# FFN gate and up products as three 256-column matmuls each, with the FFN's rows moved by 128 bytes

## Chip, cores and metric

The kernel runs on one core of a Trainium2 chip. The time is the device time of one execution in microseconds; 856.22 us is the median of three runs before the change (856.12 to 857.07).

## What is computed

A block of four mixers (pool, latent attention, conformer convolution, short convolution), then two layers of a mixer and a feed-forward network (FFN), on 256 rows of 1024 columns in float32. The part that the change touches, for each of the two layers:

```python
FFN_HIDDEN = 2816
def swiglu_ffn(x, w_gu, w_down):
    gate, up = jnp.split(x @ w_gu, 2, axis=-1)       # x: 256 x 1024, w_gu: 1024 x 5632
    return (jax.nn.silu(gate) * up) @ w_down         # w_down: 2816 x 1024
...
x = layer_norm_2(DEEPNORM_ALPHA * x + y, ln_g[i, 0], ln_b[i, 0])          # y: the mixer's output
x = layer_norm_2(DEEPNORM_ALPHA * x + swiglu_ffn(x, ffn_w_gu[i], ffn_w_down[i]), ln_g[i, 1], ln_b[i, 1])
```

## The kernel before

The order of the work is written out by hand, engine by engine, and engines wait for one another on semaphores. Weights come in slots of 512 KB (128 partitions x 1024 float32), one DMA each on SyncE's queue, into a ring of nine (`RING`). ScalarE rounds a slot to `w_hi` (L1293), VectorE writes the rest of the rounding to `w_lo` (L1730, over the landed data), both up to six slots ahead of TensorE (`lead`). A product in full precision is then three products of rounded numbers: high by high, high by low, low by high. The activations are kept in the same two parts, transposed, in one buffer `x_parts`: eight chunks of 128 model columns for the high part, then eight for the low part, each chunk 320 floats (`PITCH`, 1280 bytes) with its 256 rows from float 16 (`META`) on.

Addresses matter for what follows, modulo 256 bytes and per partition. The ring starts at 128 (an assertion says so) and so does every 128-column block of weights or is 512 bytes further; `x_parts` starts at 0, so the rows at `META` start at 64. `ffn_lo` is the low part moved by `FFN_PAD` (16 floats), at 128; it is used for the inputs of the two FFNs (tags `x2`, `x4`). `h_hi` and `h_lo`, the FFN's hidden values, start at 128.

A matmul has a stationary operand, which is loaded as weights into the array (128 columns), and a moving one, which streams through it. The stages that matter here:

- `t_slot` (through `t_stage`): weights are stationary, the rows move; outputs come transposed. For each of two output blocks and four chunks, three matmuls of 256 columns (`exact`, L618 to L620). With `x_hi` from its first column it is 272 columns (16 rows in front).
- `wide_slot` (through `wide_stage`): the same outputs with two matmuls. `with_both` (L656) streams the high rows and then the low rows, 512 columns, against the high weights, through a view that steps from one part to the other (`x_pair`); `with_high` (L660) streams the high rows against the low weights. A bank then holds two half sums.
- `n_first`, `n_slots`, the down stage: rows (or hidden values) are stationary, 512 columns of weights move. The first four slots of an FFN (gates 0 and 1) run in `n_first`: L738 and L739 on the high rows, L741 on the low rows.

An FFN's gate and up stage has 44 slots a layer: four in `n_first`, two in `wide_stage` (up 0), the transposes of gates 0 and 1 (L1146), 34 in `wide_stage` (up 1 to gate and up 9), four in `t_stage` (gate and up 10, `LAST_H`). Two slots make one output of 256 hidden columns (`gate1_5`, say) in one of two pairs of PSUM banks, `acc[:, pair]`, taken in turn; TensorE opens a pair when its last reader has raised `evacuated`. For a wide output VectorE adds the two half sums (`both_parts`, L2373, into `gate_sum` or `up_sum`) and raises `evacuated`; ScalarE takes the Silu of `gate_sum` (L1630, raises `h_gated`), VectorE multiplies (L2399, raises `hidden_ready`), ScalarE rounds to `h_hi` (L1640), VectorE writes `h_lo` (L1738). For output 10 ScalarE's Silu and VectorE's product read PSUM themselves. The down stage follows, which streams `w_down` under `h_hi` and `h_lo`.

Of the kernel before, what the change touches and what calls it, by code (L numbers as in the profile page):

```python
# [25 lines left out]
P = 128  # L26
# [17 lines left out]
FCH = FFN // P  # L44
LAST_H = FFN // 256 - 1
HD = 128
# [146 lines left out]
PITCH = 320  # L193
FFN_PAD = 16


def hybrid_stack(nc, d, out):
    with ExitStack() as ctx:
# [27 lines left out]
        xt_hi, xt_lo = plane(META, ROWS), plane(KC * PITCH + META, ROWS)  # L226
        ffn_lo = plane(KC * PITCH + META + FFN_PAD, ROWS)

        def low(tag):
            return ffn_lo if tag in ("x2", "x4") else xt_lo  # L230

        def x_pair(k):
            return bass.AP(planes, k * PITCH + META, [[2 * KC * PITCH, P], [KC * PITCH + FFN_PAD, 2], [1, ROWS]])

# [136 lines left out]
        h_gate = place("h_gate", [2, ROWS])  # L371
        gate_sum = place("gate_sum", [2, ROWS])
        up_sum = place("up_sum", [2, ROWS])
        hidden = place("hidden", [2, ROWS])
# [33 lines left out]
        def sem(name):  # L408
# [10 lines left out]
            "conv_done", "cum_ready", "e_ready", "end_ready", "exp_done", "gain_loaded", "gain_scaled", "gg0_ready",  # L419
            "gg1_ready", "gk_cleared", "gk_loaded", "glu_ready", "h_gated", "h_rounded", "hidden_ready", "h_split", "heads_done", "intra_ready",  # L420
            "k_spread", "ke_ready", "ki_ready", "kr_roped", "kv_normed", "la_abs", "la_log", "m_added", "m_exp",
# [183 lines left out]
        def _(pe):  # L605
# [38 lines left out]

            def wide_slot(sl, p, half):

                ready(sl)
                hi = w_hi[:, sl.ring(), :].rearrange("p (c n) -> p c n", c=4)
                lo = w_lo[:, sl.ring(), :].rearrange("p (c n) -> p c n", c=4)
                for b in range(2):  # L650
                    for c in range(4):
                        k = half * 4 + c
                        cols = slice(b * P, b * P + P)

                        def with_both():
                            return pe.matmul(acc[:, p, b, :].rearrange("p (s n) -> p s n", s=2), hi[:, c, cols],  # L656
                                             x_pair(k), start=k == 0, stop=k == KC - 1)

                        def with_high():
                            return pe.matmul(acc[:, p, b, 0:ROWS], lo[:, c, cols], xt_hi[:, k, :], start=False, stop=False)  # L660

                        if k == 0:
                            with_both()
                            mm = with_high()
                        else:
                            with_high()
                            mm = with_both()
                mm.then_inc(weights_used, 1)

            def wide_stage(first, count, out0):  # L670

                for sl in slots(first, count):
                    o = out0 + sl.index // 2
                    if sl.index % 2 == 0:
                        open_out(OUTS[o])
                    wide_slot(sl, o % 2, sl.index % 2)

            def first_slots(turn):
# [30 lines left out]
            def n_first(stage, name, tag):  # L709
# [4 lines left out]
                for t in range(TILES):  # L714
                    rows = slice(t * P, t * P + P)
                    for part in range(2):
                        for j in range(2):
# [5 lines left out]
                            for q in (2 * j, 2 * j + 1):  # L723
# [10 lines left out]
                                for c in range(2):  # L734
                                    k, cols = q * 2 + c, slice(c * 512, c * 512 + 512)
                                    dst = acc[:, pair(name), t, :]
                                    if part == 0:
                                        pe.matmul(dst, xt_hi[:, k, rows], w_hi[:, sl.ring(), cols], start=k == 0, stop=False)  # L738
                                        pe.matmul(dst, xt_hi[:, k, rows], w_lo[:, sl.ring(), cols], start=False, stop=False)  # L739
# [534 lines left out]
        def _(act):  # L1274
# [219 lines left out]
            def round_rows(tag, u):  # L1494

                t, lo, n = TURNED[u]
                name = "%s_%d" % (tag, u)
                await_full(act, name)
                nc.scalar.copy(xt_hi[:, lo:lo + n, t * P:t * P + P], bank(name)[:, 0:n * P]  # L1499
                               .rearrange("p (c r) -> p c r", c=n)).then_inc(s["x_rounded"], 1)  # L1500
# [110 lines left out]
            def swiglu(layer):  # L1611
                tag = "gu%d" % layer
                for sl in slots(FIRST[tag], COUNT[tag]):
# [11 lines left out]
                    if sl.index >= 8 and sl.index % 4 == 1:  # L1625
                        b = sl.index // 4
                        gate = "gate%d_%d" % (layer, b)
                        if b < LAST_H:
                            await_out(act, gate)
                            nc.scalar.activation(h_gate[:], gate_sum[:], ACT.Silu).then_inc(s["h_gated"], 1)  # L1630
                        else:
                            slot_done(act, tag, sl.index)
                            copy_out(h_gate[:], out_t(gate), gate, ACT.Silu)
                    if sl.index in (5, 7) or sl.index >= 8 and sl.index % 4 == 3:

                        if b < LAST_H:
                            act.wait_ge(s["hidden_ready"], layer * (FCH // 2 - 1) + b + 1)
                        else:
                            await_out(act, "up%d_%d" % (layer, b))
                        nc.scalar.copy(halves(h_hi, b), hidden[:]).then_inc(s["h_rounded"], 1)  # L1640
# [67 lines left out]
        def _(dve):  # L1708
# [423 lines left out]
            def rest_rows(tag, u):  # L2132
# [4 lines left out]
                read(rest(low(tag)[:, lo:lo + n, t * P:t * P + P], bank(name)[:, 0:n * P].rearrange("p (c r) -> p c r", c=n),  # L2137
                          xt_hi[:, lo:lo + n, t * P:t * P + P]), name)

# [229 lines left out]

            def both_parts(dst, name):  # L2370

                parts = acc[:, pair(name), :, :].rearrange("p b (s n) -> p b n s", s=2)
                taken(nc.vector.tensor_reduce(dst[:], parts, AX.X, ALU.add), name)  # L2373

            def swiglu(layer):
                tag = "gu%d" % layer
                for sl in slots(FIRST[tag], COUNT[tag]):
                    lead(sl)
                    if sl.index >= 8 and sl.index % 4 == 1 and sl.index // 4 < LAST_H:
                        slot_done(dve, tag, sl.index)  # L2380
                        both_parts(gate_sum, "gate%d_%d" % (layer, sl.index // 4))
                    if sl.index in (5, 7) or sl.index >= 8 and sl.index % 4 == 3:
                        b = sl.index // 4 if sl.index >= 8 else sl.index // 2 - 2
                        slot_done(dve, tag, sl.index)
                        up = "up%d_%d" % (layer, b)
                        wide = b < LAST_H
                        if wide:
                            both_parts(up_sum, up)
                        if b < 2:
                            await_read(dve, "gt%d_%d" % (layer, b))  # L2390
                        elif wide:
                            dve.wait_ge(s["h_gated"], layer * (LAST_H - 2) + b - 1)
# [4 lines left out]
                        if wide:  # L2397
                            await_out(dve, up)
                            nc.vector.tensor_tensor(hidden[:], h_gate[:], up_sum[:], ALU.mult).then_inc(s["hidden_ready"], 1)  # L2399
                        else:  # L2400
                            taken(nc.vector.tensor_tensor(hidden[:], h_gate[:], out_t(up), ALU.mult), up)
                        dve.wait_ge(s["h_rounded"], layer * (FCH // 2) + b + 1)
# [58 lines left out]
        def _(pool):  # L2461
# [71 lines left out]
            def rest_tile0(tag):  # L2533

                for j in range(2):
                    await_read(pool, "%s_%d" % (tag, j))
                    nc.gpsimd.tensor_tensor(low(tag)[:, 4 * j:4 * j + 4, 0:P], y[:, 0, j * 512:j * 512 + 512]  # L2537
                                            .rearrange("p (c r) -> p c r", c=4), xt_hi[:, 4 * j:4 * j + 4, 0:P].bitcast(F32),
                                            ALU.subtract).then_inc(s["x_rest"], 1)
# [76 lines left out]
```

## Time and profile before

| | |
|---|---|
| median of three runs | 856.22 us |
| the profiled execution | 855.29 us |
| its span, first to last instruction | 853.5 us |
| TensorE busy, matmul records | 841.4 us, 5390 |
| VectorE, ScalarE, GpSimd busy | 630.3, 426.9, 79.5 us |
| granted TensorE clock, mean | 0.998 |

A row of the timeline holds the start of an instruction, how long it lasted, its engine and line, what it wrote and read, and how many it stands for. Matmuls overlap: the next one starts long before the last one's end, and their ends are modelled. The time that one takes from the engine is therefore the distance between starts. A stretch's row gives the busy time of each engine in it with the number of records; a few records are missing in the trace, so the numbers of matmuls that are divided by come from the code.

### The profile page before, as it was taken

Reading aid. Unit: us, or ns where it says so; the run is one execution under the profiler, and the core shown is the slowest. Engines: PE = TensorE matmul, PEld = TensorE weight load, DVE = VectorE, ACT = ScalarE, POOL = GpSimd, SP = SyncE. Lnnn points to the kernel's source line nnn. Section 1 sums busy time; section 2 is a strip of 40 time slices with the busy share of each in tenths; the row PEclk is TensorE's granted clock in tenths of the full one; section 3 lists DMA queues with packets and bytes.
Section 4 is the critical chain, followed back from the end, with each engine's and each line's share of the span. In section 5 each row is a group of like instructions: output and inputs, shape, how many; then the busy total and the mean of one; then the engine's idle time right before and its main releaser. Section 6 shows DMA issues by size and latency. Waiting matters only on the chain.

```text
span 853.5 us, 13053 instructions
## 1 busy us (share of the span) xinstructions
PE 841.4 (99%) x5390; PEld 749.8 (88%) x5390; DVE 630.3 (74%) x880; ACT 426.9 (50%) x613; POOL 79.5 (9%) x82
## 2 busy tenths in 40 slices
PE   9999999999999999999999999999999999999995
PEld 7998999998988987878888988889988888889885
DVE  6899957788686776787777764678978777778436
ACT  6646554456755863444444443256554544445320
POOL 0440100122003001020000000021101100000000
PEclk9999999999999999999999999999999999999999
DMA  9963776663357752467656555486545666565531
GB/s 286 289 182 94 210 206 185 188 182 124 116 153 230 226 173 84 140 204 240 187 184 196 189 187 192 132 274 199 171 138 157 221 190 197 183 191 193 183 115 50
DMA packets 121989, 154.46 MB, mean 181 GB/s; under 512 B 11663, under 2 KB 98090, under 8 KB 121930
## 3 DMA queue, kind: packets, MB, share of 16 engines
q1 hardware_dynamic: 119978, 148.23, 57.0%
q0 software_dynamic: 1872, 5.26, 1.8%
q8 instruction: 43, 0.70, 0.3%
q14 instruction: 16, 0.13, 0.0%
q10 hardware_dynamic: 80, 0.13, 0.0%
HBM read 151.48 MB, written 1.05 MB: 179 GB/s over the span
## 4 chain that ended last, share of the span: by engine, by line
PE 94%; DVE 4%; DMA 1%; issue 0%; ACT 0%; SPq 0%; DVEq 0%
PE acc L618 19%; PE acc L620 19%; PE acc L619 19%; PE acc L656 16%; PE acc L660 8%; PE acc L741 1%; PE acc L738 1%; PE acc L739 1%; DVE w_lo L1730 1%; PE misc L819 1%; PE acc L689 1%; PE misc L877 1%; DMA x<-in_x 1%; PE misc L1103 0%; PE misc L1080 0%
## 5 line engine op out<-in xcount | busy, mean ns | idle before, releaser
L1730 DVE TENSOR_TENSOR w_lo<-staged,w_hi 128x1024 fp32r<-128x1024 f32 (+1 forms) x274 | 334.0, 1240 | 129.9 <-ACT w_hi L1293 129.2
L1293 ACT CAST w_hi<-staged 128x1024 fp32r<-128x1024 f32 (+1 forms) x274 | 278.4, 1044 | 93.0 <-DMA staged<-in_ffn_w_down 44.7
L618 PE MATMUL acc<-x_parts,w_hi 128*128 128x256 f32 (+2 forms) x712 | 201.7, 283 | 0.6 <-DVE y_gated L1990 0.6
L619 PE MATMUL acc<-x_parts,w_hi 128*128 128x256 f32 (+2 forms) x712 | 198.1, 278 | 0.0
L620 PE MATMUL acc<-x_parts,w_lo 128*128 128x256 f32 (+2 forms) x712 | 198.0, 278 | 0.0
L656 PE MATMUL acc<-x_parts,w_hi 128*128 128x512 f32 x576 | 195.8, 393 | 0.0
L660 PE MATMUL acc<-x_parts,w_lo 128*128 128x256 f32 x576 | 149.5, 280 | 0.0
L618 PEld LDWEIGHTS acc<-x_parts,w_hi 128*128 128x128 f32 x712 | 133.9, 188 | 2.3 <-issue 1.0
L619 PEld LDWEIGHTS acc<-x_parts,w_hi 128*128 128x128 f32 x712 | 133.8, 188 | 0.7 <-issue 0.2
L620 PEld LDWEIGHTS acc<-x_parts,w_lo 128*128 128x128 f32 x712 | 133.8, 188 | 0.0
L656 PEld LDWEIGHTS acc<-x_parts,w_hi 128*128 128x128 f32 x576 | 103.7, 188 | 18.3
L660 PEld LDWEIGHTS acc<-x_parts,w_lo 128*128 128x128 f32 x576 | 108.2, 188 | 5.9
L618 PE MATMUL acc<-w_hi,h_hi 128*128 128x512 f32 (+1 forms) x176 | 66.4, 377 | 0.0
L619 PE MATMUL acc<-w_lo,h_hi 128*128 128x512 f32 (+1 forms) x176 | 66.3, 377 | 0.0
L620 PE MATMUL acc<-w_hi,h_lo 128*128 128x512 f32 (+1 forms) x176 | 66.2, 376 | 0.0
L1640 ACT CAST h_hi<-hidden 128x512 fp32r<-128x512 f32 x22 | 13.6, 620 | 69.7 <-DVE hidden L2399 64.9
L620 PEld LDWEIGHTS acc<-w_hi,h_lo 128*128 128x128 f32 x176 | 33.1, 188 | 6.2
L618 PEld LDWEIGHTS acc<-w_hi,h_hi 128*128 128x128 f32 x176 | 33.1, 188 | 6.1
L619 PEld LDWEIGHTS acc<-w_lo,h_hi 128*128 128x128 f32 x176 | 33.1, 188 | 6.0
L2537 POOL TENSOR_TENSOR x_parts<-y,x_parts 128x512 fp32r<-128x512 f32 x8 | 10.4, 1299 | 267.8 <-ACT y L1503 267.8
L1499 ACT CAST x_parts<-misc 128x512 fp32r<-128x512 f32 (+1 forms) x20 | 9.6, 503 | 47.1 <-PE misc L819 47.1
L1630 ACT ACTIVATE h_gate<-gate_sum 128x512 f32<-128x512 f32 x16 | 10.1, 632 | 41.8 <-DVE gate_sum L2373 41.8
(395 smaller groups left out, 1252.8 us busy)
## 6 DMA issues: line engine op xcount, KB each, us to landing
staged<-in_ffn_w_gu SPq DMA_DIRECT2D x88, 512.0 KB, 3.6
staged<-in_w_in SPq DMA_DIRECT2D x58, 512.0 KB, 3.8
staged<-in_ffn_w_down SPq DMA_DIRECT2D x44, 512.0 KB, 3.3
staged<-in_gla_w_in SPq DMA_DIRECT2D x24, 512.0 KB, 4.4
staged<-in_moba_w_in SPq DMA_DIRECT2D x24, 512.0 KB, 3.9
staged<-in_w_o SPq DMA_DIRECT2D x8, 512.0 KB, 3.9
staged<-in_gla_w_out SPq DMA_DIRECT2D x8, 512.0 KB, 3.9
staged<-in_moba_w_out SPq DMA_DIRECT2D x8, 512.0 KB, 3.8
```

The lines of the kernel that those rows point to most:

```text
L618: pe.matmul(dst, st_hi, mv_hi, start=start, stop=False)
L619: pe.matmul(dst, st_hi, mv_lo, start=False, stop=False)
L620: return pe.matmul(dst, st_lo, mv_hi, start=False, stop=stop)
L656: return pe.matmul(acc[:, p, b, :].rearrange("p (s n) -> p s n", s=2), hi[:, c, cols], x_pair(k), start=k == 0, stop=k == KC - 1)
L660: return pe.matmul(acc[:, p, b, 0:ROWS], lo[:, c, cols], xt_hi[:, k, :], start=False, stop=False)
L689: mm = pe.matmul(acc[:, pair("z0"), b, 0:KEYS], st[:, c, b * P:b * P + P], mv[:, k, :], start=k == 0 and st is hi and mv is x_hi, stop=k = ...
L1293: nc.scalar.copy(hi, raw).then_inc(rounded, 1)
L1499: nc.scalar.copy(xt_hi[:, lo:lo + n, t * P:t * P + P], bank(name)[:, 0:n * P] .rearrange("p (c r) -> p c r", c=n)).then_inc(s["x_rounded"], 1)
L1630: nc.scalar.activation(h_gate[:], gate_sum[:], ACT.Silu).then_inc(s["h_gated"], 1)
L1640: nc.scalar.copy(halves(h_hi, b), hidden[:]).then_inc(s["h_rounded"], 1)
L1730: nc.vector.tensor_tensor(lo, raw, hi, ALU.subtract).then_inc(split, 1)
L2537: nc.gpsimd.tensor_tensor(low(tag)[:, 4 * j:4 * j + 4, 0:P], y[:, 0, j * 512:j * 512 + 512] .rearrange("p (c r) -> p c r", c=4), xt_hi[:, ...
```

## The change

All FFN outputs after `n_first` go through `t_stage`, three matmuls of 256 columns for each chunk and block; `wide_slot`, `wide_stage`, `x_pair`, the sums of halves with their two buffers and the semaphores `h_gated` and `hidden_ready` go away. Silu and product read PSUM for every output as they did for the last one. The FFN's inputs, both parts, now start at float 48 of each chunk (`FFN_AT`), byte 192 modulo 256, instead of 64 for the high and 128 for the low part. Everything that writes or reads the tags `x2` and `x4` follows (`high`, `low`). The stages between, with tags `x1` and `x3`, keep their place.

```diff
-FFN_PAD = 16
+FFN_AT = META + 32
...
-        ffn_lo = plane(KC * PITCH + META + FFN_PAD, ROWS)
+        ffn_hi, ffn_lo = plane(FFN_AT, ROWS), plane(KC * PITCH + FFN_AT, ROWS)
+
+        def high(tag):
+            return ffn_hi if tag in ("x2", "x4") else xt_hi
...
-        def x_pair(k):
-            return bass.AP(planes, k * PITCH + META, [[2 * KC * PITCH, P], [KC * PITCH + FFN_PAD, 2], [1, ROWS]])
...
-                                        pe.matmul(dst, xt_hi[:, k, rows], w_hi[:, sl.ring(), cols], start=k == 0, stop=False)
+                                        pe.matmul(dst, high(tag)[:, k, rows], w_hi[:, sl.ring(), cols], start=k == 0, stop=False)
...
-                wide_stage(FIRST[tag] + 4, 2, OUT["up%d_0" % layer])
+                t_stage(FIRST[tag] + 4, 2, OUT["up%d_0" % layer], ffn_hi, ffn_lo)
...
-                wide_stage(FIRST[tag] + 6, COUNT[tag] - 10, OUT["up%d_1" % layer])
-                t_stage(FIRST[tag] + COUNT[tag] - 4, 4, OUT["gate%d_%d" % (layer, LAST_H)], xt_hi, ffn_lo)
+                t_stage(FIRST[tag] + 6, COUNT[tag] - 6, OUT["up%d_1" % layer], ffn_hi, ffn_lo)
...
-                        if b < LAST_H:
-                            await_out(act, gate)
-                            nc.scalar.activation(h_gate[:], gate_sum[:], ACT.Silu).then_inc(s["h_gated"], 1)
-                        else:
-                            slot_done(act, tag, sl.index)
-                            copy_out(h_gate[:], out_t(gate), gate, ACT.Silu)
+                        slot_done(act, tag, sl.index)
+                        copy_out(h_gate[:], out_t(gate), gate, ACT.Silu)
...
-                        slot_done(dve, tag, sl.index)
-                        both_parts(gate_sum, "gate%d_%d" % (layer, sl.index // 4))
...
-                        if wide:
-                            both_parts(up_sum, up)
...
+                        taken(nc.vector.tensor_tensor(hidden[:], h_gate[:], out_t(up), ALU.mult), up)
```

VectorE in the middle of a layer's gate and up stage, one gate and up output, before (`w_lo` rows are weight splits of later slots, `acc` is PSUM):

```order
L1730 TENSOR_TENSOR w_lo<-staged,w_hi 128x1024 [waits rounded] x2
L2373 TENSOR_REDUCE gate_sum<-acc 128x512 [waits weights_used]
L1730 TENSOR_TENSOR w_lo<-staged,w_hi 128x1024 [waits rounded] x2
L2373 TENSOR_REDUCE up_sum<-acc 128x512 [waits weights_used]
L2399 TENSOR_TENSOR hidden<-h_gate,up_sum 128x512 [waits evacuated0,h_split,h_gated]
L1738 TENSOR_TENSOR h_lo<-hidden,h_hi 128x512 [waits h_rounded]
```

and the same output now:

```order
L1685 TENSOR_TENSOR w_lo<-staged,w_hi 128x1024 [waits rounded] x4
L2339 TENSOR_TENSOR hidden<-h_gate,acc 128x512 [waits h_split,evacuated1,weights_used]
L1693 TENSOR_TENSOR h_lo<-hidden,h_hi 128x512 [waits h_rounded]
```

Both sums are gone, four splits run together, and the product waits for the Silu through the semaphore of the gate's bank pair (`evacuated1`) and for the up slots themselves (`weights_used`).

ScalarE at the same place, before (`w_hi` rows are the rounding of later slots):

```order
L1630 ACTIVATE h_gate<-gate_sum 128x512 [waits evacuated1]
L1293 CAST w_hi<-staged 128x1024 [waits landed2]
L1293 CAST w_hi<-staged 128x1024 [waits landed3]
L1640 CAST h_hi<-hidden 128x512 [waits hidden_ready]
```

and now:

```order
L1263 ACTIVATE h_gate<-acc 128x512 [waits weights_used]
L1256 CAST w_hi<-staged 128x1024 [waits landed2]
L1256 CAST w_hi<-staged 128x1024 [waits landed3]
L1595 CAST h_hi<-hidden 128x512 [waits evacuated0]
```

The order is the same; the Silu waits for TensorE's slot instead of VectorE's sum, and it is now what raises `evacuated1`.

## Rows read from the trace of the kernel before

**Rows 1.** The page: busy times, granted clock by slices, chain that ended last.

```profile
PE 841.4 (99%) x5390; PEld 749.8 (88%) x5390; DVE 630.3 (74%) x880; ACT 426.9 (50%) x613; POOL 79.5 (9%) x82
...
PEclk9999999999999999999999999999999999999999
...
PE 94%; DVE 4%; DMA 1%; issue 0%; ACT 0%; SPq 0%; DVEq 0%
```

**Rows 2.** Groups by line and shape: count | busy us, mean ns | idle before.

```profile
L656 PE MATMUL acc<-x_parts,w_hi 128*128 128x512 f32 x576 | 195.8, 393 | 0.0
...
L660 PE MATMUL acc<-x_parts,w_lo 128*128 128x256 f32 x576 | 149.5, 280 | 0.0
...
L2373 DVE TENSOR_REDUCE up_sum<-acc 128x512 f32<-128x1024 f32 x20 | 24.3, 1216 | 0.0
L2373 DVE TENSOR_REDUCE gate_sum<-acc 128x512 f32<-128x1024 f32 x16 | 19.5, 1217 | 0.0
```

**Rows 3.** Stretches: from:to us, length, busy (records), clock, DMA share, GB/s.

```profile
388.02:482.63 94.61, 94.61 (x548) 1.00 0.63 196
482.63:494.07 11.44, 11.44 (x98) 1.00 0.57 188
677.72:772.34 94.62, 94.62 (x547) 1.00 0.62 196
772.34:783.78 11.44, 11.44 (x97) 1.00 0.58 185
```

**Rows 4.** All waits of TensorE between 370 and 500 us: total us, times, longest.

```profile
PE misc L819 <- DVE x L2212: 0.5, 1, 0.5
```

**Rows 5.** Timeline (start us, us, line, what, count), z to pool gates: 118 triples between.

```profile
98.50 0.28 PE L618 MATMUL acc<-x_parts,w_hi 128*128 128x256 f32 x1
...
138.62 0.28 PE L618 MATMUL acc<-x_parts,w_hi 128*128 128x256 f32 x1
```

**Rows 6.** Timeline, moba_qk slot after attention scores: 6 triples between.

```profile
591.03 0.28 PE L618 MATMUL acc<-x_parts,w_hi 128*128 128x256 f32 x1
...
593.15 0.28 PE L618 MATMUL acc<-x_parts,w_hi 128*128 128x256 f32 x1
```

**Rows 7.** Timeline, end of the second down stage, 256 columns: 21 between.

```profile
839.04 0.28 PE L618 MATMUL acc<-w_hi,h_hi 128*128 128x256 f32 x1
...
841.56 0.28 PE L618 MATMUL acc<-w_hi,h_hi 128*128 128x256 f32 x1
```

**Rows 8.** Timeline, first z blocks, 272 columns: 27 triples between.

```profile
34.18 0.29 PE L618 MATMUL acc<-x_parts,w_hi 128*128 128x272 f32 x1
...
44.44 0.29 PE L618 MATMUL acc<-x_parts,w_hi 128*128 128x272 f32 x1
```

**Rows 9.** Timeline, second down stage, 512 columns: 15 between.

```profile
828.16 0.39 PE L618 MATMUL acc<-w_hi,h_hi 128*128 128x512 f32 x1
...
831.56 0.39 PE L618 MATMUL acc<-w_hi,h_hi 128*128 128x512 f32 x1
```

**Rows 10.** Timeline, gla_v1, weights moving: 21 between.

```profile
298.63 0.39 PE L618 MATMUL acc<-w_hi,x_parts 128*128 128x512 f32 x1
...
303.44 0.39 PE L618 MATMUL acc<-w_hi,x_parts 128*128 128x512 f32 x1
```

**Rows 11.** Timeline, two matmuls of a pair and the next, first FFN.

```profile
462.60 0.39 PE L656 MATMUL acc<-x_parts,w_hi 128*128 128x512 f32 x1
462.83 0.28 PE L660 MATMUL acc<-x_parts,w_lo 128*128 128x256 f32 x1
462.95 0.39 PE L656 MATMUL acc<-x_parts,w_hi 128*128 128x512 f32 x1
```

**Rows 12.** Timeline, VectorE and ScalarE in the first FFN: [idle before <-releaser].

```profile
414.17 1.22 DVE L2373 TENSOR_REDUCE gate_sum<-acc 128x512 f32<-128x1024 f32 x1
...
417.02 1.23 DVE L1730 TENSOR_TENSOR w_lo<-staged,w_hi 128x1024 fp32r<-128x1024 f32 x1 [1.63 <-ACT w_hi L1293]
...
415.42 0.63 ACT L1630 ACTIVATE h_gate<-gate_sum 128x512 f32<-128x512 f32 x1 [2.61 <-DVE gate_sum L2373]
```

More of the change, by code:

```diff
@@ L44 @@
 FCH = FFN // P
-LAST_H = FFN // 256 - 1
 HD = 128
@@ L371, in hybrid_stack @@
         h_gate = place("h_gate", [2, ROWS])
-        gate_sum = place("gate_sum", [2, ROWS])
-        up_sum = place("up_sum", [2, ROWS])
         hidden = place("hidden", [2, ROWS])
@@ L643, in t_stage @@
                            first=sl.index % 2 == 0, last=sl.index % 2 == 1)
[L645 to L664, printed above, removed]
-                        else:
[L666 to L676, printed above, removed]
             def first_slots(turn):
@@ L737, in n_first @@
                                     if part == 0:
-                                        pe.matmul(dst, xt_hi[:, k, rows], w_hi[:, sl.ring(), cols], start=k == 0, stop=False)
-                                        pe.matmul(dst, xt_hi[:, k, rows], w_lo[:, sl.ring(), cols], start=False, stop=False)
+                                        pe.matmul(dst, high(tag)[:, k, rows], w_hi[:, sl.ring(), cols], start=k == 0, stop=False)
+                                        pe.matmul(dst, high(tag)[:, k, rows], w_lo[:, sl.ring(), cols], start=False, stop=False)
                                     else:
@@ L1498, in round_rows @@
                 await_full(act, name)
-                nc.scalar.copy(xt_hi[:, lo:lo + n, t * P:t * P + P], bank(name)[:, 0:n * P]
+                nc.scalar.copy(high(tag)[:, lo:lo + n, t * P:t * P + P], bank(name)[:, 0:n * P]
                                .rearrange("p (c r) -> p c r", c=n)).then_inc(s["x_rounded"], 1)
@@ L1627, in swiglu @@
                         gate = "gate%d_%d" % (layer, b)
-                        if b < LAST_H:
-                            await_out(act, gate)
-                            nc.scalar.activation(h_gate[:], gate_sum[:], ACT.Silu).then_inc(s["h_gated"], 1)
-                        else:
-                            slot_done(act, tag, sl.index)
-                            copy_out(h_gate[:], out_t(gate), gate, ACT.Silu)
+                        slot_done(act, tag, sl.index)
+                        copy_out(h_gate[:], out_t(gate), gate, ACT.Silu)
                     if sl.index in (5, 7) or sl.index >= 8 and sl.index % 4 == 3:
[L1636 to L1639, printed above, removed]
+                        await_out(act, "up%d_%d" % (layer, b))
                         nc.scalar.copy(halves(h_hi, b), hidden[:]).then_inc(s["h_rounded"], 1)
@@ L2137, in rest_rows @@
                 read(rest(low(tag)[:, lo:lo + n, t * P:t * P + P], bank(name)[:, 0:n * P].rearrange("p (c r) -> p c r", c=n),
-                          xt_hi[:, lo:lo + n, t * P:t * P + P]), name)
+                          high(tag)[:, lo:lo + n, t * P:t * P + P]), name)
             dve.wait_ge(s["gain_scaled"], 1)
@@ L2368, in _ @@
             out_stage("gla_out", 0)
-            def both_parts(dst, name):
-                parts = acc[:, pair(name), :, :].rearrange("p b (s n) -> p b n s", s=2)
-                taken(nc.vector.tensor_reduce(dst[:], parts, AX.X, ALU.add), name)
             def swiglu(layer):
@@ L2378, in swiglu @@
                     lead(sl)
-                    if sl.index >= 8 and sl.index % 4 == 1 and sl.index // 4 < LAST_H:
-                        slot_done(dve, tag, sl.index)
-                        both_parts(gate_sum, "gate%d_%d" % (layer, sl.index // 4))
                     if sl.index in (5, 7) or sl.index >= 8 and sl.index % 4 == 3:
@@ L2385, in swiglu @@
                         up = "up%d_%d" % (layer, b)
-                        wide = b < LAST_H
-                        if wide:
-                            both_parts(up_sum, up)
                         if b < 2:
                             await_read(dve, "gt%d_%d" % (layer, b))
-                        elif wide:
-                            dve.wait_ge(s["h_gated"], layer * (LAST_H - 2) + b - 1)
                         else:
@@ L2396, in swiglu @@
                             dve.wait_ge(s["h_split"], layer * (FCH // 2) + b)
[L2397 to L2401, printed above, removed]
+                        taken(nc.vector.tensor_tensor(hidden[:], h_gate[:], out_t(up), ALU.mult), up)
                         dve.wait_ge(s["h_rounded"], layer * (FCH // 2) + b + 1)
@@ L2537, in rest_tile0 @@
                     nc.gpsimd.tensor_tensor(low(tag)[:, 4 * j:4 * j + 4, 0:P], y[:, 0, j * 512:j * 512 + 512]
-                                            .rearrange("p (c r) -> p c r", c=4), xt_hi[:, 4 * j:4 * j + 4, 0:P].bitcast(F32),
+                                            .rearrange("p (c r) -> p c r", c=4), high(tag)[:, 4 * j:4 * j + 4, 0:P].bitcast(F32),
                                             ALU.subtract).then_inc(s["x_rest"], 1)
```

2 lines of the change are left out of this document (1 added, 1 removed).

## The prediction

> **What bounds the kernel now.** I read the page first. TensorE is busy for 99% of the span, carries 94% of the chain that ended last, and its granted clock is in the top tenth in every slice, so the upper of its two levels, 2.4 GHz [rows 1]. Then I asked what it waits for between 370 and 500 us, around the first FFN: one wait of 0.5 us ahead of a transpose, none in the gate and up stage; the groups of its two FFN lines have an idle time of 0.0 [rows 2, 4]. So only TensorE's own pace counts there, and a change of that pace goes to the end of the kernel one for one. A busy share can't show it, because matmuls overlap (a 256-column one lasts 0.28 us in the rows, and the next starts 0.11 to 0.12 us after it). I go by the distance from start to start.
>
> The stage is four pieces long. In each layer 272 pairs of one 512-column matmul (L656) and one 256-column matmul (L660) take 94.6 us, 347.8 ns a pair, and then 32 triples of three 256-column matmuls take 11.44 us, 357.5 ns a triple [rows 3]. Ahead of them lie 16 more pairs before the transposes of the first gates. Over both layers that is 576 pairs and 64 triples.
>
> **What a column costs, and what comes on top.** At the same alignment a 512-column matmul starts 226.7 ns after the one before (3.40 us for 15) and a 256-column one 120.0 ns (2.52 us for 21) [rows 7, 9]; the difference gives 0.417 ns a column. So 256 columns are 106.7 ns, 512 are 213.3, and a pair and a triple have the same 768 columns, 320 ns. The change saves no column. It trades two matmuls for three, and moves the address of the rows that stream. All is in the excess over 0.417 ns a column, which hides in the overlap of one matmul's stream with the load of the next one's weights.
>
> That excess depends on where the streamed operand starts, modulo 256 bytes, against the stationary one. The weight ring and h_hi, h_lo start at 128, x_parts at 0 with a pitch of 1280 bytes, and the rows at META add 64. So, streamed minus stationary:
> - 192 (rows at META, and eight triples of u_sc at the same offset): 118 triples in 40.12 us, 340.0 a triple, 113.3 ns a matmul, excess 6.7 [rows 5]. After some interruptions by other matmuls a slot runs at a second pace instead: 6 triples in 2.12 us, 117.8 ns, excess 11.1 [rows 6].
> - 0 (down stage): excess 13.3 at 256 columns, 13.4 at 512 [rows 7, 9].
> - 128 (x_hi from column 0, 272 columns): 27 triples in 10.26 us, 126.7 ns, less 113.3: 13.3 [rows 8].
> - 64 (weights streamed under rows at META, 512 columns): 21 in 4.81 us, 229.0, excess 15.7 [rows 10].
> - L656, which starts at 192 and goes over to 0: 0.23 us to L660 and 0.12 from there, 28 ns of excess for the two together, of which 16 or so are L656's [rows 11].
>
> **The change part by part.** No row has 256 columns at 64, so I bound it. Below: no excess at all, 106.7 ns. Above: the 512-column excess at 64, 15.7, gives 122.4 ns. I take 113.3, what 192 has, because of the pattern above: 0 and 128 have the same excess (13.3), and where 64 and 192 can both be seen, in 512-column matmuls, they lie together too (15.7 and about 16) and apart from 0. If 64 pairs with 192 as 128 pairs with 0, a 256-column matmul at 64 goes at 192's pace.
>
> 1. The 576 pairs become triples at 340.0: 576 x (347.8 - 340.0) = 4.5 us less.
> 2. The 64 triples at the stage's end had one operand at 192 and one at 0; now both are at 64: 64 x (357.5 - 340.0) = 1.1 us less.
> 3. The row-major first stage keeps its matmuls; its stationary rows move, so 64 becomes 192 (32 matmuls a layer) and 0 becomes 192 (16 a layer). With 64 and 192 alike the first are free; the 16 may go from 226.7 to 229: 2 x 16 x 2.3 = 0.07 us more. Nothing.
> 4. VectorE loses 36 sums of the two halves, 43.8 us busy [rows 2], and ScalarE's Silu reads the accumulators itself, when the weights of the gate's second slot are used. Nobody waited for those sums except ScalarE, which was idle ahead of it [rows 12]; TensorE did not. I cost it at nothing. The cover is the pair of accumulators: TensorE comes back to a gate's pair after two slots, 5.4 us, and the Silu takes 0.6. On VectorE the product waits where the sum waited; behind it are the weight splits (1.2 us each, four in 10.9 us), ahead by the same number of slots as before.
> 5. The supply of weights: four slots in 10.9 instead of 11.1 us, 2% more, at DMA shares of 0.6 [rows 3]. Free.
>
> Sum: 4.5 + 1.1 = 5.6 us. The profiled execution took 855.29 us (span 853.5), the median of three runs is 856.22; 5.6 less gives 849.7 for such an execution and **850.6** against the median.
>
> **The rivals.**
> *A, slower: 64 is a bad place for 256 columns as well.* The mechanism is the meeting of the two reads, with the place in every FFN triple, 640 of them. For it: three of the four offsets seen have an excess of 13 or more, 192 alone is low, and at 512 columns 64 is worse than 0. Against it: the grouping above, and L656, which at 192 is as bad as 64 while 256 columns at 192 are good. At 0's 120.0 a triple is 360: 576 x 12.2 + 64 x 2.5 = 7.2 us more, 863.4. At 122.4 it is 367.2: 11.8 us more, 868.0. It decides from 116.2 ns a matmul up, where 640 triples take as long as the 223.2 us of today.
> *B, the second pace.* A layer's 38 slots after the transposes run without an interruption, so whatever pace they fall into holds for 100 us. At 117.8 in both layers: triples of 353.4, 576 x 5.6 - 64 x 4.1 = 3.0 us more, 859.2. One layer at each pace: 1.3 less, 854.9. For it: slots at 192 do so after attention's matmuls [rows 6]. Against: the long stretch at 192, begun after other matmuls too, kept 113.3 [rows 5].
> *C, the two reads don't meet at all.* Then the excess falls below 192's. Without any, 640 triples take 204.8 us, 18.4 less, 837.8; halfway to 113.3 it is 844.2. For it: the rows show that the excess is not fixed. Against: nothing in this trace is below 6.7.
> The Trainium skill (TensorE: Matmul & The Clock Gate, Step-by-step: what each phase is for) says that TensorE reads streamed operand and weights through two independent ports, so that loading the next weights takes nothing from the running matmul; its figure for the start-to-start distance (Back-to-back issue gap), columns over 2.4 GHz plus 2.5 ns, would make a triple 327.5 ns and the kernel 842.6, by the page an estimate. The rows differ with the address (113.3, 117.8, 120.0 at the same 256 columns), so this trace doesn't bear that rule out, and I give C little.
> *D, the change doesn't do what it says* (a new wait of TensorE's for ScalarE or VectorE): 40 gate and up outputs; if each cost 0.2 us, 8 us of the gain would go and it would be slower by 2.4. The cover of 5.4 against 0.6 us speaks against it.
>
> **How the numbers follow.** Forecast (113.3 in both layers) 0.42; C 0.10; one layer at each pace 0.08; B in both 0.13; A at 120 0.17, at 122.4 0.07; D 0.03. Likeliest: 850.6. The range leaves out C and the upper end of A, together with D 0.20: from 848.5 to 864.5. The forecast's own range is 848.5 to 852. About 0.2% (1.7 us) is what a measurement of this kernel can tell from no change. Faster: 0.42 + 0.10 = 0.52. Same (one layer each): 0.08. Slower: 0.13 + 0.17 + 0.07 + 0.03 = 0.40.
>
> **What would show it.** In the changed kernel's timeline the starts of the FFN's 256-column matmuls: 0.113 us apart for the forecast, 0.118 for B, 0.120 or more for A, 0.107 to 0.112 for C; one layer from its transposes to the first down matmul (304 triples) 103.4 us instead of 106.05 for the forecast, 107.4 for B, 109.4 or more for A. Waits of TensorE for ScalarE's h_gate or VectorE's hidden would show D. VectorE's busy time must fall by about 44 us with no effect on the end. The forecast is wrong if the distance at 64 isn't that at 192, since all the rest of it is zeros.

## The result, and the profile after

The changed kernel takes 858.85 us (median of 11 runs, 858.29 to 859.44) where the kernel before took 856.43 (11 runs, 855.82 to 857.29): a ratio of 1.0026, 95% interval 1.0017 to 1.0035. It is slower by 0.26%. The forecast was 850.6, faster. Rival B, the second pace of 117.8 ns in both layers, had given 859.2.

The changed kernel's page (profiled execution 859.10 us, span 857.4), beside [rows 1]:

```profile
PE 844.7 (99%) x5966; PEld 776.8 (91%) x5966; DVE 589.1 (69%) x844; ACT 426.4 (50%) x613; POOL 79.9 (9%) x82
...
PEclk9999999999999999999999999999999999999998
...
PE 94%; DVE 4%; DMA 1%; issue 1%; ACT 0%; SPq 0%; DVEq 0%
```

VectorE gave back 41.2 us of busy time (some 44 were expected) and nothing followed from it; TensorE bounds as before, and its granted clock is in the top tenth in all slices but the last.

The two FFN stretches of the changed kernel, from the first matmul after the transposes to the first down matmul (from:to us, length, TensorE busy (records), clock, DMA share, GB/s), beside [rows 3], whose pieces add to 106.05 and 106.06:

```profile
388.11:495.60 107.49, 107.49 (x915) 1.00 0.62 191
680.08:787.58 107.50, 107.50 (x915) 1.00 0.62 192
```

Each layer is 1.44 us longer. The timeline inside the first stretch, two first matmuls of a triple (L615 is L618 of before) with 30 triples between:

```profile
399.85 0.28 PE L615 MATMUL acc<-x_parts,w_hi 128*128 128x256 f32 x1
...
410.45 0.28 PE L615 MATMUL acc<-x_parts,w_hi 128*128 128x256 f32 x1
```

10.60 us over 30 is 353.3 ns a triple, 117.8 a matmul: the pace of [rows 6], kept for 912 matmuls in either layer, and for the 48 ahead of the transposes too. 304 x 353.3 is 107.4, and the first two starts after the transposes are 0.2 us apart instead of 0.118; the stretch is accounted for.

TensorE's waits of the changed kernel over the first FFN, 370 to 500 us, beside [rows 4], and the product's and the Silu's groups (count | busy us, mean ns | idle before):

```profile
PE misc L783 <- DVE x L2167: 0.4, 1, 0.4
```

```profile
L2339 DVE TENSOR_TENSOR hidden<-h_gate,acc 128x512 f32<-128x512 f32 x22 | 15.1, 686 | 31.8 <-PE acc L617 31.1 <-ACT h_gate L1586 0.7
...
L1263 ACT ACTIVATE h_gate<-acc 128x512 f32<-128x512 f32 x18 | 10.8, 600 | 41.6 <-PE acc L617 41.6
```

The one wait of TensorE is the one of before. Silu and product wait for TensorE's last matmul (L617), TensorE never for them. So no new wait was made, and rival D is out.

Of the 3.9 us between the two profiled spans 2.88 lie in the two stretches and 0.83 between the layers (from 495.60 to 680.08 it is 184.48 us, and from 494.07 to 677.72 in [rows 3] 183.65). Part of that is one wait, in the changed kernel's list of TensorE's waits from 495.6 to 679.3 us, which the list of before doesn't have:

```profile
PE misc L1172 <- issue: 0.5, 1, 0.5
```

No cause for it shows. The medians differ by 2.42 us, less than the spans do, so the part outside the FFN is not the same in every execution.

### The profile page after: what moved, and what is told of

The parts are those of the page before. It is cut to its first block, busy times and chain, and to the rows that moved or that the text cites. A ratio compares the mean times of both kernels' runs of the same rounds, so it can differ in the third digit from the quotient of the medians.

```text
span 857.4 us, 14169 instructions
## 1 busy us (share of the span) xinstructions
PE 844.7 (99%) x5966; PEld 776.8 (91%) x5966; DVE 589.1 (69%) x844; ACT 426.4 (50%) x613; POOL 79.9 (9%) x82
## 4 chain that ended last, share of the span: by engine, by line
PE 94%; DVE 4%; DMA 1%; issue 1%; ACT 0%; SPq 0%; DVEq 0%
PE acc L615 27%; PE acc L616 27%; PE acc L617 27%; PE acc L705 1%; PE acc L702 1%; PE acc L703 1%; DVE w_lo L1685 1%; PE misc L783 1%; PE acc L653 1%; PE misc L841 1%; DMA x<-in_x 1%; PE misc L1067 0%; PE misc L1044 0%; DVE x L2167 0%; PE misc L917 0%
## 5 line engine op out<-in xcount | busy, mean ns | idle before, releaser
L615 PE MATMUL acc<-x_parts,w_hi 128*128 128x256 f32 (+2 forms) x1288 | 362.6, 282 | 0.6 <-DVE y_gated L1945 0.6
L616 PE MATMUL acc<-x_parts,w_hi 128*128 128x256 f32 (+2 forms) x1288 | 359.0, 279 | 0.0
L617 PE MATMUL acc<-x_parts,w_lo 128*128 128x256 f32 (+2 forms) x1288 | 358.7, 278 | 0.0
L615 PEld LDWEIGHTS acc<-x_parts,w_hi 128*128 128x128 f32 x1288 | 242.2, 188 | 2.3 <-issue 1.0
L616 PEld LDWEIGHTS acc<-x_parts,w_hi 128*128 128x128 f32 x1288 | 241.7, 188 | 0.7 <-issue 0.2
L617 PEld LDWEIGHTS acc<-x_parts,w_lo 128*128 128x128 f32 x1288 | 241.8, 188 | 0.0
L615 PE MATMUL acc<-w_hi,h_hi 128*128 128x512 f32 (+1 forms) x176 | 66.4, 377 | 0.0
L617 PE MATMUL acc<-w_hi,h_lo 128*128 128x512 f32 (+1 forms) x176 | 66.2, 376 | 0.0
L615 PEld LDWEIGHTS acc<-w_hi,h_hi 128*128 128x128 f32 x176 | 33.1, 188 | 6.1
L617 PEld LDWEIGHTS acc<-w_hi,h_lo 128*128 128x128 f32 x176 | 33.1, 188 | 6.1
L2339 DVE TENSOR_TENSOR hidden<-h_gate,acc 128x512 f32<-128x512 f32 x22 | 15.1, 686 | 31.8 <-PE acc L617 31.1
L1263 ACT ACTIVATE h_gate<-acc 128x512 f32<-128x512 f32 x18 | 10.8, 600 | 41.6 <-PE acc L617 41.6
L615 PE MATMUL acc<-w_hi,x_parts 128*128 128x512 f32 x64 | 26.0, 407 | 0.0
L702 PE MATMUL acc<-w_hi,x_parts 128*128 128x512 f32 x64 | 25.9, 405 | 0.0
L1693 DVE TENSOR_TENSOR h_lo<-hidden,h_hi 128x512 fp32r<-128x512 f32 x22 | 15.2, 692 | 15.1 <-ACT h_hi L1595 15.1
```

Source lines behind the costliest of these rows:

```text
L615: pe.matmul(dst, st_hi, mv_hi, start=start, stop=False)
L616: pe.matmul(dst, st_hi, mv_lo, start=False, stop=False)
L617: return pe.matmul(dst, st_lo, mv_hi, start=False, stop=stop)
L702: pe.matmul(dst, high(tag)[:, k, rows], w_hi[:, sl.ring(), cols], start=k == 0, stop=False)
L1263: nc.scalar.activation(dst, src, func, **kw).then_inc(evacuated[OUT[name] % 2], 1)
L1693: return nc.vector.tensor_tensor(dst, src, hi.bitcast(F32), ALU.subtract)
```

## The experiments

Three theories stood at the start. Theory 1: the pace belongs to the address of the streamed rows against the weights. Theory 2: there are two paces, and the start of a stretch picks one. Theory 3: the loss is in removed sums and moved waits. "Offset" is streamed minus stationary operand, modulo 256 bytes; the 256 is an assumption that no run varies.

**Rows at offset 192, 0 and 128.** Three copies of the changed kernel that differ in one number:

```
-FFN_AT = META + 32
+FFN_AT = META          # offset 192
+FFN_AT = META + 16     # offset 0
+FFN_AT = META + 48     # offset 128
```

> The changed kernel with the FFN's rows back at float 16 of each chunk, both parts: 192 against the weights modulo 256 bytes instead of 64; everything else as in the changed kernel. Theory 1 (the pace of a 256-column matmul belongs to its offset; 192 has 113.3 ns and 64 has 117.8): 640 triples fall from 353.4 to 340.0 ns, 8.6 us less than the changed kernel, about 850.3 us, starts 0.113 us apart in all four FFN stretches. Theory 2 (there are two paces at either offset, and what runs ahead of a stretch picks one): the FFN stretches begin after the same matmuls as now, so they may stay at 117.8: 858.9 us, or 854.6 with one layer at each. Theory 3 (the loss is not in the pace but in removed sums and moved waits): no change from 858.9.

> The changed kernel with the FFN's rows at float 32: offset 0 against the weights. Theory 1: the down stage's 256-column matmuls at offset 0 start 120.0 ns apart, so triples of 360.0 instead of 353.4: 640 x 6.6 = 4.2 us more, 863.1 us. Theory 2: some stretch stays at 117.8 or goes to 113.3, so 858.9 or less. Theory 3: 858.9.

> The changed kernel with the FFN's rows at float 64: offset 128 against the weights. Theory 1, with the excess of 13.3 ns that 272 columns at offset 128 showed: 120.0 ns a matmul, as at offset 0, 863.1 us. If offsets come in pairs 128 apart (0 with 128, 64 with 192) it is the same number as the kernel with offset 0. Theory 2: 858.9 or less. Theory 3: 858.9.

Measured: 192: 851.58 us, ratio to before 0.9938 (0.9926 to 0.9951). 0: 863.20, 1.0072 (1.0059 to 1.0086). 128: 861.21, 1.0052 (1.0039 to 1.0064). The stretch after the transposes, first with the rows at 192, both layers:

```profile
388.42:491.88 103.46, 103.46 (x915) 1.00 0.63 199
675.34:778.80 103.46, 103.46 (x916) 1.00 0.63 199
```

and two rows of its timeline, 30 triples apart:

```profile
399.74 0.28 PE L615 MATMUL acc<-x_parts,w_hi 128*128 128x256 f32 x1
...
409.94 0.28 PE L615 MATMUL acc<-x_parts,w_hi 128*128 128x256 f32 x1
```

340.0 ns a triple. The same stretch of the first layer at offset 0:

```profile
388.41:497.92 109.51, 109.51 (x916) 1.00 0.61 187
```

and at offset 128:

```profile
388.67:496.98 108.31, 108.31 (x916) 1.00 0.61 189
```

Over 304, without the first start, 360.0 and 356.0 ns a triple. Nothing but an address differs between these kernels, so theory 3 is out: with the same missing sums and the same waits the time goes from 0.6% below before to 0.7% above. At offset 192 the forecast's triple of 340.0 and its layer of 103.4 came out, and offset 0 gave 863.2 where 863.1 was expected. At 128 the time missed the expected 863.1 by 1.9 us, because the long stretches went at 118.7 ns a matmul and not at 0's 120.0. The stretch of 48 ahead of the transposes did go at 120.0 there, in both layers; in the first, two rows of it 14 triples apart:

```profile
382.47 0.28 PE L615 MATMUL acc<-x_parts,w_hi 128*128 128x256 f32 x1
...
387.51 0.28 PE L615 MATMUL acc<-x_parts,w_hi 128*128 128x256 f32 x1
```

5.04 us, 360.0 ns a triple: offset 128 has shown two paces as well.

**Between them: 224 and 160.** `FFN_AT = META + 8` and `META - 8`.

> The changed kernel with the FFN's rows at float 24: offset 224, between 192 (113.3 ns, 851.6 us) and 0 (120.0 ns, 863.2 us). Theory I (the excess changes smoothly with the offset): about 116.7 ns, 857.4 us. Theory II (it is a matter of 64-byte blocks, the address rounded down): as 192, 851.6 us. Theory III (a read that starts inside a 64-byte block costs a further read): 120 ns or worse, 863 us or more.

> The changed kernel with the FFN's rows at float 8: offset 160, between 128 (119.0 ns, 861.2 us) and 192 (113.3 ns, 851.6 us). Theory I (smooth): about 116 ns, 856.4 us. Theory II (64-byte blocks): as 128, 861.2 us. Theory III (starts inside a block are worse than either): over 861 us. If the least excess lies off 192 on this side, below 851.6.

Measured: 860.23 us, 1.0045 (1.0028 to 1.0061), and 861.15 us, 1.0053 (1.0038 to 1.0068). First layer at 224:

```profile
388.30:496.31 108.01, 108.01 (x916) 1.00 0.61 190
```

and at 160:

```profile
388.08:496.39 108.31, 108.31 (x915) 1.00 0.61 190
```

355.0 and 356.0 ns a triple: of the six places tried 192 is the best, and a narrow one. 32 bytes to either side cost 15 and 16 ns a triple, and the smooth theory (857.4, 856.4) failed at both. For 224 all three numbers missed; for 160 the one of 64-byte blocks fits, so none of the three theories holds at both.

**Another start, at 64 and at 192.** One matmul more ahead of each of 40 outputs, 20 a layer (the texts of the added matmuls and of the pauses say 38), of a width that changes from output to output:

```
+                    if mv_hi is ffn_hi and sl.index % 2 == 0:
+                        ready(sl)
+                        w = 16 + o * 22 % 240
+                        pe.matmul(acc[:, o % 2, 0, 0:w], w_hi[:, sl.ring(), 0:P], mv_hi[:, 0, 0:w], start=True, stop=True)
```

> The changed kernel (rows at offset 64) with one more matmul ahead of the first slot of each FFN output of the transposed stages, 38 in all, of 16 to 254 columns, another width for each output; it writes into the accumulator that the output opens anew, so the results stay the same. It shifts the moment at which each stretch of 48 matmuls begins. The added matmuls cost some 60 ns each, 2.3 us. Theory 1 (117.8 belongs to offset 64): every stretch of 48 stays at 117.8 ns, 861 us. Theory 2 (the start picks one of two paces): the stretches fall apart into some at 113.3 and some at 117.8; with half of them at 113.3, 4.3 us less, 857 us.

> The same added matmuls (38, of 16 to 254 columns, ahead of the first slot of each FFN output of the transposed stages, overwritten by the output itself) in the kernel with the FFN's rows at offset 192. At offset 64 all 40 stretches of 48 had stayed at 117.8 ns. Theory 1a (an offset has one pace, and the slow short slots seen at 192 elsewhere are an effect of attention around them): all FFN stretches at 113.3, about 851.6 us plus the 6 us that the added matmuls cost at offset 64, 857.5. Theory 2a (192 has two paces and the start picks, 64 has only the slow one): a part of the stretches at 117.8, each 0.21 us more; at the share of the short slots elsewhere, some 8 of 31, ten of 40, 2 us more: 859.5.

Measured: 864.90 and 861.93 us (one run each). At 64 the 40 added matmuls cost 6.0 us and not 2.3. At 192 it was the share of slow stretches that was under-estimated: 851.2, the same 6.0 and 24 times 0.21 us give 862.2. At 64 all 40 FFN stretches of 48 matmuls went at 117.8 ns. At 192, 16 of them went at 113.3 and 24 at 117.8. So theory 2 holds for 192: there the pace of a stretch changes with its start. At 64 none of 40 starts found the quicker pace.

**A pause ahead of each output.** TensorE waits until its own slot before is through:

```
+                    if mv_hi is ffn_hi and sl.index % 2 == 0:
+                        pe.wait_ge(weights_used, sl.at)
```

> The changed kernel (rows at offset 64) with TensorE waiting, ahead of the first slot of each FFN output of the transposed stages, until its own slot before is through: 38 pauses of some 0.3 us, 11 us more in all. With added matmuls ahead of it each stretch at 64 had started at 117.8 ns; with the ring moved, 4 of 28 stretches at offset 64 went at 113.3 after a pause. If a pause, and not the offset, opens the fast pace, a good part of the 40 stretches goes at 113.3. If offset 64 in the FFN has the slow pace alone, all 40 stay at 117.8; at the share seen with the moved ring, about 6 of 40 are fast.

> The same pauses with the FFN's rows at offset 192. If a fresh start opens the fast pace at 192, all 40 stretches go at 113.3 ns, and the kernel takes 851 us plus 11 of pauses. If the pace there is a matter of the start's moment, some stay at 117.8, as after the added matmuls (26 of 42 slow).

Measured: 873.61 and 869.81 us (one run each; at 64 the pauses cost 14.8 us, and 11 were expected). At 192, 12 of 40 stretches went at 113.3 and 28 at 117.8 (the texts above say 26 of 42 for the added matmuls; it is 24 of 40). Three outputs in a row at 192, each from its second triple to its sixteenth, 14 triples apart; 0.6 us between outputs hold the pause:

```profile
394.53 0.28 PE L615 MATMUL acc<-x_parts,w_hi 128*128 128x256 f32 x1
...
399.47 0.28 PE L615 MATMUL acc<-x_parts,w_hi 128*128 128x256 f32 x1
...
400.52 0.28 PE L615 MATMUL acc<-x_parts,w_hi 128*128 128x256 f32 x1
...
405.28 0.28 PE L615 MATMUL acc<-x_parts,w_hi 128*128 128x256 f32 x1
...
406.31 0.28 PE L615 MATMUL acc<-x_parts,w_hi 128*128 128x256 f32 x1
...
411.26 0.28 PE L615 MATMUL acc<-x_parts,w_hi 128*128 128x256 f32 x1
```

4.94, 4.76 and 4.95 us: 353, 340 and 354 ns a triple, in turn. At 64 two outputs in a row, and so all 40:

```profile
396.81 0.28 PE L615 MATMUL acc<-x_parts,w_hi 128*128 128x256 f32 x1
...
401.76 0.28 PE L615 MATMUL acc<-x_parts,w_hi 128*128 128x256 f32 x1
...
402.81 0.28 PE L615 MATMUL acc<-x_parts,w_hi 128*128 128x256 f32 x1
...
407.75 0.28 PE L615 MATMUL acc<-x_parts,w_hi 128*128 128x256 f32 x1
```

4.95 and 4.94. A pause doesn't open the quicker pace at 64.

**The ring moved instead of the rows.** The ring at 0 modulo 256, so that unmoved rows get another offset:

```
-SLOT, RING, LEAD, TAIL = 1024, 9, 6, (5, 8)
+SLOT, RING, LEAD, TAIL = 1024, 8, 6, (5, 8)
...
-        cursor = [(nc.sbuf_base + 63) // 64 * 64]
+        cursor = [(nc.sbuf_base + 255) // 256 * 256]
```

> The changed kernel with the weight ring at 0 instead of 128 modulo 256 bytes (one slot fewer in it, eight, so that it fits): the FFN's rows keep their own address (192), but lie 192 from the weights; the rows of the other transposed stages keep theirs (64), but lie 64 from them. Only the pace is read, as the smaller ring moves the supply. If the offset between the two operands decides: FFN stretches at 113.3 (or 117.8 where the start picks it), the other stages' stretches all at 117.8. If the streamed operand's own address decides: FFN stretches all at 117.8 as now, the other stages at 113.3 and 117.8 as now.

Measured: 902.75 us (one run); only the pace counts here. The granted clock was 0.98 over the span, but 1.00 in the FFN's stretches and in the one shown. Two rows of the long stretch before the gates, 118 triples apart as in [rows 5], the rows where they were and the weights moved, so at offset 64:

```profile
98.63 0.28 PE L615 MATMUL acc<-x_parts,w_hi 128*128 128x256 f32 x1
...
140.33 0.28 PE L615 MATMUL acc<-x_parts,w_hi 128*128 128x256 f32 x1
```

41.70 us, 353.4 ns a triple, where [rows 5] had 340.0. Of the 31 unbroken stretches outside the FFN 7 went at 117.8 before, at offset 192, and 27 here, at 64; the other four went at 113.3 (the text of the pauses says 4 of 28). The FFN, whose rows kept byte 192 and now lie 192 from the weights, ran at 113.3 through its first layer. So the offset between the two operands decides, not the streamed address alone. 64 is not barred from 113.3, but it got there only in 4 of these 31 stretches, and in none of the 84 FFN stretches of the changed kernel, the added matmuls and the pauses. In the second FFN layer one late start was followed by the slow pace for the rest of it, here in the timeline of TensorE:

```profile
725.35 0.28 PE L615 MATMUL acc<-x_parts,w_hi 128*128 128x256 f32 x1
...
725.69 0.28 PE L615 MATMUL acc<-x_parts,w_hi 128*128 128x256 f32 x1
...
726.03 0.32 PE L615 MATMUL acc<-x_parts,w_hi 128*128 128x256 f32 x1
726.18 0.28 PE L616 MATMUL acc<-x_parts,w_hi 128*128 128x256 f32 x1
...
726.41 0.28 PE L615 MATMUL acc<-x_parts,w_hi 128*128 128x256 f32 x1
...
726.77 0.28 PE L615 MATMUL acc<-x_parts,w_hi 128*128 128x256 f32 x1
...
727.12 0.28 PE L615 MATMUL acc<-x_parts,w_hi 128*128 128x256 f32 x1
```

Triples of 0.34, then one start of 0.15 instead of 0.113 us (726.03 to 726.18), and from there 0.353. It was seen once.

**Each half of the change alone.** Triples without the move (`ffn_hi` at `META`, `ffn_lo` at `META + 16`, as before), and the move without the triples (before's pairs and sums, both parts at `META + 32`, `x_pair` stepping from one to the other):

```
-FFN_AT = META + 32
+FFN_AT = META + 16
...
-        ffn_hi, ffn_lo = plane(FFN_AT, ROWS), plane(KC * PITCH + FFN_AT, ROWS)
+        ffn_hi, ffn_lo = plane(META, ROWS), plane(KC * PITCH + FFN_AT, ROWS)
```

```
-            return bass.AP(planes, k * PITCH + META, [[2 * KC * PITCH, P], [KC * PITCH + FFN_PAD, 2], [1, ROWS]])
+            return bass.AP(planes, k * PITCH + FFN_AT, [[2 * KC * PITCH, P], [KC * PITCH, 2], [1, ROWS]])
```

And the pairs with both parts at 192 (`FFN_PAD = 0`).

> Half of the change alone: three 256-column matmuls per chunk and no sums of halves, but the FFN's rows where they were before (high at 192, low at 0 from the weights). By the triples of the kernel before at these places, 357.5 ns, 640 triples take 640 x (357.5 - 353.4) = 2.6 us more than the changed kernel, 861.5 us. If what the sums and waits cost or free counted, the two kernels would differ by something else than the pace in their stretches.

> The other half alone: pairs of 512 and 256 columns and the sums as before, but both parts of the FFN's rows at offset 64. If pairs follow the 256-column paces, 64 (117.8) is worse than 192 (113.3): at least 576 x 4.4 = 2.6 us more than before, 859.0 us, and 64 triples 0.3 us less. If a pair has its own best place (it lost 2 us when its low rows went from 0 to 192), the time may go either way: between 854 and 862 us.

> The kernel before with the FFN's low rows put back under the high ones' place (padding 0): the 512-column matmul then streams 192 and 192 instead of 192 and 0. Theory 1 (the excess belongs to the offset that a read has while the next weights load): the 512-column matmul ends at 192 instead of 0, where the 256-column excess is 6.7 instead of 13.3, so a pair falls by up to 6.6 ns: 576 x 6.6 = 3.8 us less than 856.4, and 64 triples go from 357.5 to 340.0, 1.1 us less: 851.5 us. Rival (the crossing from one offset to another is what keeps the pair at 347.8): not less than 856.4 us but for the 1.1, or more.

Measured: triples alone 858.87 us, 1.0025 (1.0016 to 1.0034); the move alone 859.41, 1.0033 (1.0022 to 1.0044); pairs at 192 858.47, 1.0022 (1.0013 to 1.0032). In the kernel with the move alone GpSimd still took the low part of the first half of the rows from the old place of the high ones, so that its low rows hold other numbers; its instructions are the same in number and size. The first layer's stretch, triples alone:

```profile
388.87:496.36 107.49, 107.49 (x915) 1.00 0.61 191
```

the move alone:

```profile
388.60:495.86 107.26, 107.26 (x643) 1.00 0.61 191
```

pairs at 192, all of the stretch and its 272 pairs alone:

```profile
388.60:495.65 107.05, 107.05 (x643) 1.00 0.62 192
...
388.60:484.34 95.74, 95.74 (x547) 1.00 0.62 192
```

Three things follow. The splitting alone, at the old places, costs all of the 1.44 us a layer, and moving the rows to 64 on top adds nothing: high at 192 with low at 0 gives triples of 353.3, as both at 64 do, and not the 357.5 that I took from before's 32 triples. Those ran at the same place, right behind pairs, so here too one place has shown two paces. Second, of the three places tried for pairs the old one was the best: 347.8 ns with 192 and 0, against 95.74 / 272 = 352.0 with both parts at 192, and 352.8 with both at 64 (95.95 us for the 272 pairs of the move alone). So the place that is best for 256-column triples is not the best for pairs. Whether pairs at 192 can fall into two paces as triples do is not shown. Third, no half of the change gains anything; only triples with both parts at 192 do.

**The best one again.**

> The kernel with three 256-column matmuls and rows at offset 192 a second time, since its five times spread over 2.4 us (850.32 to 852.72). If the start of a stretch picks its pace anew in every execution, a layer's stretch of 912 falls to the slow pace now and then, and single times come out 4 us higher, near 855.5; if the natural start always leads to 113.3 there, all times stay within 850 to 853, and the spread is that of short stretches elsewhere (0.1 to 0.4 us each). Median about 851.5.

Measured: 850.71 us (850.54 to 851.16), ratio to before 0.9928 (0.9914 to 0.9941). Its two stretches:

```profile
388.22:491.68 103.46, 103.46 (x916) 1.00 0.64 199
675.68:779.14 103.46, 103.46 (x915) 1.00 0.65 199
```

Both profiles had 113.3 in all four FFN stretches, and none of the ten times lies 4 us above the others. So in the long FFN stretch the kernel's own start led to the quicker pace each time, as far as two profiles and ten times tell. It is not so elsewhere: of the 31 unbroken stretches outside the FFN 9 went at 117.8 in either profile, but not the same 9; 12 of the 31 changed their pace between two executions of this one kernel. One of them, 38 triples of it, first in the profile of the first set and then in the second:

```profile
172.05 0.28 PE L615 MATMUL acc<-x_parts,w_hi 128*128 128x256 f32 x1
...
184.98 0.28 PE L615 MATMUL acc<-u_conf_hi,w_hi 128*128 128x256 f32 x1
```

```profile
171.69 0.28 PE L615 MATMUL acc<-x_parts,w_hi 128*128 128x256 f32 x1
...
185.11 0.28 PE L615 MATMUL acc<-u_conf_hi,w_hi 128*128 128x256 f32 x1
```

12.93 and 13.42 us, 340.3 and 353.2 ns a triple. So the program alone does not fix the pace at 192.

This version, the changed kernel with `FFN_AT = META`, is 0.6 to 0.7% faster than the one before and, by the ratios to it, 0.9 to 1.0% faster than the changed one.

## Why the prediction failed

**What bounds, and how to read it: right.** TensorE's start-to-start distance in the FFN was all that counted; the profile after has no new wait there, and the layers' lengths follow the pace to a tenth of a microsecond (304 x 353.3, 304 x 340.0, 304 x 360.0).

**The failed step** is "I take 113.3, what 192 has" for 256 columns at offset 64. It measured 117.8. Term 1 was to be 4.5 us less and is 576 x (353.3 - 347.8) = 3.2 more; term 2 was to be 1.1 less and is 64 x (357.5 - 353.3) = 0.3 less. Together 2.9 more; the two FFN stretches, which hold 544 of the 576, show 2.88. The ground for that step was a pattern, "if 64 pairs with 192 as 128 pairs with 0", and it did not hold: 0 and 128 were alike in the stretches of 48 only (120.0) and apart in the long ones (120.0 and 118.7), and 192 stands alone. That 64 and 192 lie together at 512 columns was no evidence for 256: the pairs, slower with both parts at 192 (352.0) than with 192 and 0, show that what suits a 256-column matmul need not suit a pair with a 512-column one. I had bounded the unknown from 106.7 to 122.4 and then took its value from the wrong one of the rows seen; 117.8 was in [rows 6] as the second pace.

**Rival B came out, by a mechanism that I had half right.** I held that a stretch falls into one of two paces by its start and that the long ones keep 113.3. The first half holds at 192: 340 or 353 by the start, kept until the next interruption but for one late start. The second does not: stretches of 96 and 120 matmuls at 192 went at 117.8 in one execution of the best kernel and at 113.3 in the other; the one of 360 and the FFN's own of 912 kept 113.3 in both. At 64 the choice is hardly there: 117.8 in the changed kernel's four stretches, in 40 of 40 after added matmuls, 40 of 40 after pauses, and 27 of 31 with the ring moved.

**A, C and D.** A (120.0) is what offset 0 does, 863.2 against the 863.4 worked out, but not 64. C: no stretch of 48 or more in any of these kernels went below 113.3. The Trainium skill (TensorE: Matmul & The Clock Gate, Back-to-back issue gap) gives the distance by the number of columns alone, so the same at every address; the measured 113.3, 117.8, 118.7 and 120.0 ns at the same 256 columns decide against that. D: no wait came.

**The zeros.** The sums were free, as said: 41.2 us less of VectorE's time, and the kernel at 192 has the length that its pace gives. The 2% more in the supply of weights was free too; at 192 the slots run faster still (199 GB/s in the stretch against 191) and TensorE doesn't wait. The first stage with its moved stationary rows took 12.70 and 12.71 us before (from 368.97 to 381.66 in the first layer) and 12.75 in either layer after (368.91 to 381.66): 0.1 us more in all, where 0.07 was worked out. That it is so near is luck: the matmuls from 64 to 192, put down as free, went from 230.2 to 233.5 ns (15 distances, from 369.29 to 372.74 before and from 369.22 to 372.73 after; the same in the second layer), and a pause within the stage got shorter. So 64 and 192 are not quite alike at 512 columns either.

**What stays open:** what in a start picks 113.3 or 117.8 at 192. Added matmuls and pauses change the outcome, but equal pauses gave both in turn in the first layer and 117.8 in 19 of 20 stretches in the second, and two executions of one program differ. Nor is it settled why the natural start of the FFN ended at 113.3 in both profiles, or why 64 gives 117.8. That the excess arises where one matmul's stream overlaps the load of the next one's weights, as the prediction has it, is not shown by any run.

## What to carry to other kernels

Where TensorE bounds and its operands are alike in size, read the start-to-start distance by the place of the streamed operand against the stationary one, and try the places on the chip before choosing between forms of the matmul: here one number, 128 bytes, was worth 0.9%, more than the change of form at the old places (0.25%). A price is only good for its own width and offset; a pattern over other widths isn't a row. And undo a two-part change in its parts: here neither part gained by itself, and the form paid only at a third place, both parts at 192.

## What the runs showed of the hardware

Columns cost 320.0 ns of a triple of 256-column matmuls whose weights change each time [rows 7, 9]; the FFN's long stretches had triples of 340.0, 353.3 or 360.0 ns at offsets 192, 64 and 0, which are 3, 5 and 6 steps of 6.67 ns above it, and 355.0 to 356.0 at 224, 128 and 160. They hold for hundreds of matmuls without a break. One place can have more than one pace: 340 and 353 at 192, 360 and 356 at 128, and at 192 the same program took now one and now the other. Once, after a start that came 0.04 us late, 340 gave way to 353 for more than 860 matmuls.
